# 144 instead of 128 tokens summed from gathered rows, with dense products 368 columns wide

### Which function is being tuned?

```python
def peer_ffn(h, w_query, sub_keys, u_tab, v_tab):
    ...
    s_top, i_top = lax.top_k(scores, PEER_TOPK)
    ...
    best_s, pos = lax.top_k(cand_s, PEER_TOPK)
    expert_idx = jnp.take_along_axis(cand_i, pos, axis=-1)
    gates = jax.nn.softmax(best_s, axis=-1)
    ...
    def one_block(args):
        h_blk, i_blk, g_blk = args
        u_sel = u_tab[i_blk]
        act = jax.nn.gelu(jnp.einsum('td,thkd->thk', h_blk, u_sel).astype(jnp.float32))
        w = (g_blk * act).astype(h.dtype)
        return jnp.einsum('thk,thkd->td', w, v_tab[i_blk])
```

### What was edited?

`TD` becomes 368: 16 tokens more are summed from gathered rows. Their 16 x 128 picks are packed as 16 further picks over 128 partitions: partition p holds token p % 16, and its group p // 16 selects which 16 of that token's 128 picks it holds (eight small DMAs pack them). The packed rows have two accumulators of their own; a product with the 128x16 matrix `sel` sums the eight groups, twice for each of eight chunks. The last matrix of gates is parked in steps of 28 tokens instead of 32.

```diff
@@ -41,11 +41,13 @@
 NB = T // P
 JG = 8
 NV = 6
-TD = T - P
+SX = 16
+NPICK = P + SX
+TD = T - NPICK
 NV_ROWS = 10
 COPY_FROM = 40
 
-ONCE = {"vecs": 16, "bsrow": 32, "x": 48, "cum": 64, "keys": 96}
+ONCE = {"vecs": 16, "bsrow": 32, "x": 48, "cum": 64, "keys": 96, "packed": 96 + 16 * (P // SX)}
 PICK_GROUP = 16
 LAG = 8
 SW = 2 * T + 2 * P
@@ -79,7 +81,7 @@
 LOW_EVERY = 17
 SPREAD_FROM = 14
 TURN_AT, SPREAD_AT, SPREADS = 44, 52, 2
-TDS, TG = 2 * P, 32
+TDS, TG = 2 * P, 28
 SPREAD_OF = [[n for n in range((TD - TDS) // 4) if n // SPREADS == j - SPREAD_AT] for j in range(PK)]
 HEAD_ORDER = [(0, 0), (0, 1), (0, 2), (0, 3), (0, 4), (1, 0), (0, 5), (1, 1), (0, 6), (1, 2), (0, 7), (1, 3), (1, 4),
               (1, 5), (1, 6), (1, 7)]
@@ -414,12 +416,13 @@
         abuf, gbuf = ar("abuf", B, NV, TD), ar("gbuf", B + NV * TD, NV, TD)
         ews, er = both("ews", B + 2 * NV * TD, NV, TD), ar("er", B + 4 * NV * TD, 2, TD)
 
-        accs, act_s, share_of = ar("accs", B + 10240, 2, D), *(ar(n, B + 12288 + k * P, 1, P)[:, 0, :] for k, n in
-                                                               enumerate(("act_s", "share_of")))
+        accs = [ar(f"accs{k}", at, 1, D)[:, 0, :] for k, at in enumerate((B + 10240, B + 11264, 4096, 5120))]
+        act_s, share_of = (ar(n, B + 12288 + k * NPICK, 1, NPICK)[:, 0, :] for k, n in enumerate(("act_s", "share_of")))
         vrow = [ar(f"vrow{k}", B + at, 1, D)[:, 0, :] for k, at in
                 enumerate([16400 + D * k for k in range(7)] + [13312 + D * k for k in range(3)])]
-        row_of, act_of = (ar(n, B + 26640 + k * P, 1, P, U32)[:, 0, :] for k, n in enumerate(("row_of", "act_of")))
-        gate_s = ar("gate_s", B + 26896, 1, P)[:, 0, :]
+        wanted = ar("wanted", B + 26640, 3, NPICK)
+        row_of, act_of, gate_s = wanted[:, 0, :].bitcast(U32), wanted[:, 1, :].bitcast(U32), wanted[:, 2, :]
+        sel = ar("sel", B + 26640 + 3 * NPICK, 1, SX)[:, 0, :]
 
         silu = ar("silu", B + 26000, KD, 2 * MA)
         a1, a2, gm = t3(sm(2 * KD), 2), sm(KD), sm(KD)
@@ -659,6 +662,12 @@
                     expert_out_tile(j + R - PK)
                 sp.wait_ge(S("ea_ready"), j + 1)
                 sp.dma_start(acts_d[j], ga4[:, j % 4, :]).then_inc(S(f"act_parked{j % 4}"), 16)
+                if j == SPREAD_AT + 10:
+                    sp.wait_ge(S("picks_ready"), NB + 1)
+                    for q in range(P // SX):
+                        at = slice(q * SX, (q + 1) * SX)
+                        sp.dma_start(wanted[at, :, P:NPICK], t3(picks[:, NB - 2, :], P)[P - SX:P, :, at])\
+                            .then_inc(S("once_loaded"), 16)
                 if j == GATES_AT:
                     for tb in range(2):
                         sp.wait_ge(S(f"scattered{tb}"), 16 * PK)
@@ -1086,9 +1095,12 @@
                     last = three(psum[:, 4 * half + c, 0:TD], whl(e, 4 * kk + c), ews, b % NV, b == 0, b == PK - 1)
                     if m == PK // 2 - 1 and kk == 1:
                         if half == 0 and c == 0:
-                            pe.wait_ge(S("rows_summed"), PK + 1)
+                            pe.wait_ge(S("rows_summed"), NPICK + 1)
                         dc = 4 * half + c
-                        last = nc.tensor.transpose(psum[:, dc, TD:T], accs[:, 0, dc * P:(dc + 1) * P], ident[:, :])
+                        at = slice(dc * P, (dc + 1) * P)
+                        for q in range(2):
+                            mm(psum[:, dc, TD:TD + SX], accs[2 + q][:, at], sel, q == 0, q == 1)
+                        last = nc.tensor.transpose(psum[:, dc, TD + SX:T], accs[0][:, at], ident[:, :])
                         if c < 3:
                             last.then_inc(S("out_summed"), 1)
                 last.then_inc(PE, 1)
@@ -2199,7 +2211,7 @@
                 ve.wait_ge(S("best_exp"), tb + 1)
                 link(v.tensor_reduce(gsum, t3(bexp, TOPK), AX, ALU.add))
                 link(v.reciprocal(grec, gsum))
-                to = gate_s if tb == NB - 1 else picks[:, tb, 2 * P:3 * P]
+                to = gate_s[:, 0:P] if tb == NB - 1 else picks[:, tb, 2 * P:3 * P]
                 link(TT(t3(to, TOPK), t3(bexp, TOPK), grec.unsqueeze(2).to_broadcast([P, PH, TOPK]), ALU.mult))
                 first, second = picks[:, tb, 0:P], picks[:, tb, P:2 * P]
                 if tb == NB - 2:
@@ -2210,9 +2222,9 @@
                     v.tensor_copy(first.bitcast(U32), fb).then_inc(S("picks_ready"), 1)
                 else:
                     link(STT(fa, second, float(P), first, ALU.mult, ALU.add))
-                    link(v.tensor_copy(row_of, fa))
+                    link(v.tensor_copy(row_of[:, 0:P], fa))
                     link(TS(fb, fa, float(T), token[:, tb:tb + 1], ALU.mult, ALU.add))
-                    v.tensor_copy(act_of, fb).then_inc(S("picks_ready"), 1)
+                    v.tensor_copy(act_of[:, 0:P], fb).then_inc(S("picks_ready"), 1)
             ve.wait_ge(S("one_col_ready"), 3)
             for tb in range(NB):
                 block_picks(tb, 1 if tb >= 2 else 0)
@@ -2247,6 +2259,12 @@
             lows_to(SPREAD_AT)
             ve.wait_ge(S("gates_zeroed"), 16 * 16)
             ve.wait_ge(S("picksT_ready"), 1)
+            first, second = picks[:, NB - 2, 0:P], picks[:, NB - 2, P:2 * P]
+            link(STT(fa, second, float(P), first, ALU.mult, ALU.add))
+            link(TS(fb, fa, float(T), token[:, NB - 2:NB - 1], ALU.mult, ALU.add))
+            link(v.tensor_copy(first.bitcast(U32), fa))
+            link(v.tensor_reduce(sel, ident[:, :].rearrange("p (q t) -> p t q", t=SX), AX, ALU.add))
+            v.tensor_copy(second.bitcast(U32), fb).then_inc(S("picks_ready"), 1)
             link(v.tensor_copy(picks_hi[:, 0:P], picksT[:, 2, 0:P]))
             link(TT(picksT[:, 2, 0:P], picksT[:, 2, 0:P], picks_hi[:, 0:P].bitcast(F32), ALU.subtract))
             for n in range((TD - TDS) // 4):
@@ -2277,8 +2295,8 @@
                     ve.wait_ge(S(f"acts_picked{n % 2}"), 16 * PICK_GROUP * (n // 2 + 1))
                     link(TT(share_of[:, at], act_s[:, at], gate_s[:, at], ALU.mult))
                 ve.wait_ge(S(f"rows_loaded{k // 2 % (NV_ROWS // 2)}"), 32 * (k // NV_ROWS + 1))
-                acc, by = accs[:, k % 2, :], share_of[:, k:k + 1]
-                if k < 2:
+                acc, by = accs[k % 2 + 2 * (k >= P)], share_of[:, k:k + 1]
+                if k % P < 2:
                     ins = TS(acc, vrow[k % NV_ROWS], by, None, ALU.mult)
                 else:
                     ve.wait_ge(S("rows_summed"), k - 1)
@@ -2301,12 +2319,12 @@
                     rest_half(k + 3)
                 if k + 4 < PK:
                     rest_of_gated(k + 4)
-                while added < PK and (added + 1) * (PK - LAG - 2) <= (k + 1 - LAG) * PK:
+                while added < NPICK and (added + 1) * (PK - LAG - 2) <= (k + 1 - LAG) * NPICK:
                     add_row(added)
                     added += 1
-            assert added == PK
-            ve.wait_ge(S("rows_summed"), PK)
-            TT(accs[:, 0, :], accs[:, 0, :], accs[:, 1, :], ALU.add).then_inc(S("rows_summed"), 1)
+            assert added == NPICK
+            ve.wait_ge(S("rows_summed"), NPICK)
+            TT(accs[0], accs[0], accs[1], ALU.add).then_inc(S("rows_summed"), 1)
             for dc in range(KD):
                 if dc % 4 == 3:
                     tile_used(ve, TILE[f"vo{PK - 2 + dc // 4}"])
@@ -2401,7 +2419,8 @@
                                          in_offset=bass.IndirectOffsetOnAxis(ap=act_of[:, k:k + 1], axis=0))\
                         .then_inc(S(f"acts_picked{n % 2}"), 16)
 
-            gp.wait_ge(S("picks_ready"), NB)
+            gp.wait_ge(S("picks_ready"), NB + 1)
+            gp.wait_ge(S("once_loaded"), ONCE["packed"])
             gp.wait_ge(S("rows_copied"), 16 * PK)
             gp.wait_ge(S("gates_staged"), (TD - TDS) // 4)
             for tb in range(2):
@@ -2413,8 +2432,8 @@
                 gp.wait_ge(S(f"act_parked{k}"), 16 * (PK // 4))
             for n in range(2):
                 pick_acts(n)
-            for k in range(NV_ROWS, PK):
-                if k % PICK_GROUP == 0 and k // PICK_GROUP + 1 < PK // PICK_GROUP:
+            for k in range(NV_ROWS, NPICK):
+                if k % PICK_GROUP == 0 and k // PICK_GROUP + 1 < NPICK // PICK_GROUP:
                     pick_acts(k // PICK_GROUP + 1)
                 pick_row(k)
 
```

### Where does the old version spend its time?

One profiled execution on the slowest core, in us unless ns is written; L12 is line 12 of the kernel. 1 busy time (PEld: TensorE's weight loads), 2 busy tenths in 40 slices (PEclk: granted clock), 3 DMA queues, 4 the chain that ended last, 5 costly groups with the idle time before them and its releaser, 6 DMA issues.

```text
span 3063.7 us, 36556 instructions
## 1 busy us (share of the span) xinstructions
PE 2969.0 (97%) x13699; PEld 2437.9 (80%) x13699; DVE 2001.5 (65%) x3378; ACT 1078.4 (35%) x1652; POOL 909.7 (30%) x598
## 2 busy tenths in 40 slices
PE   8999999999999989999999999999999979999999
PEld 7877787887877765676777887888888869999999
DVE  6678534447798879945764298978222226888787
ACT  4266232223323241223543323369222323333332
POOL 0000000003304100000000168787877144556651
PEclk9999999999999999999999999999999989999999
DMA  6156435554454455433137345669866637999895
GB/s 219 51 187 225 147 111 204 194 179 165 130 173 173 148 188 192 150 114 124 53 90 236 118 135 136 143 135 206 165 141 145 242 131 271 335 362 370 310 369 210
DMA packets 331088, 564.98 MB, mean 184 GB/s; under 512 B 128664, under 2 KB 185112, under 8 KB 330528
## 3 DMA queue, kind: packets, MB, share of 16 engines
q1 hardware_dynamic: 202016, 476.96, 46.0%
q0 software_dynamic: 59392, 67.34, 8.9%
q10 hardware_dynamic: 69504, 18.35, 3.0%
HBM read 489.51 MB, written 140.12 MB: 206 GB/s over the span
## 4 chain that ended last, share of the span: by engine, by line
PE 84%; DVE 9%; issue 3%; POOL 2%; ACT 2%; DMA 0%; ACTq 0%; DVEq 0%; POOLq 0%
PE psum L684 84%; DVE psum L1918 1%; POOL wl L2351 1%; POOL gates_scratch L2371 1%; DVE wl L1542 1%; ACT wh L1122 1%; DVE trig L1637 0%; DVE yb L1754 0%; DVE trig L1640 0%; DVE trig L1639 0%; DVE trig L1642 0%; DVE trigw L1641 0%; DVE trigw L1638 0%; DVE lb L1745 0%; DVE st L1995 0%
## 5 line engine op out<-in xcount | busy, mean ns | idle before, releaser
L1542 DVE TENSOR_TENSOR wl<-ring,wh 128x1024 fp32r<-128x1024 f32 (+2 forms) x424 | 500.8, 1184 | 812.3 <-ACT wh L1122 763.6
L684 PE MATMUL psum<-h_hi,wh 128*128 128x512 f32 x2144 | 855.9, 399 | 33.0 <-DVE h_lo L1686 13.2
L684 PE MATMUL psum<-h_hi,wl 128*128 128x512 f32 x2144 | 849.5, 396 | 0.0
L684 PE MATMUL psum<-h_lo,wh 128*128 128x512 f32 x2144 | 849.3, 396 | 0.0
L1122 ACT ACTIVATE wh<-ring 128x1024 fp32r<-128x1024 f32 (+2 forms) x492 | 504.6, 1028 | 606.3 <-PE psum L684 480.3
L684 PEld LDWEIGHTS psum<-h_hi,wh 128*128 128x128 f32 x2144 | 406.1, 189 | 137.5 <-issue 39.6
L2351 POOL TENSOR_TENSOR wl<-ring,wh 128x1024 fp32r<-128x1024 f32 x68 | 175.7, 2587 | 1101.8 <-ACT wh L1122 1101.8
L684 PEld LDWEIGHTS psum<-h_hi,wl 128*128 128x128 f32 x2144 | 405.8, 189 | 95.1
L684 PEld LDWEIGHTS psum<-h_lo,wh 128*128 128x128 f32 x2144 | 406.2, 189 | 90.8 <-issue 1.7
L2371 POOL DMA_INDIRECT gates_scratch<-picks x256 | 420.4, 1642 | 108.5 <-issue 85.7
L684 PE MATMUL psum<-ews_hi,wl 128*128 128x384 f32 x1024 | 350.2, 342 | 9.8 <-issue 9.7
(11 more groups left out here) (403 smaller groups left out, 3796.4 us busy)
## 6 DMA issues: line engine op xcount, KB each, us to landing
ring<-tables SPq DMA_DIRECT2D x256, 512.0 KB
rows_scratch<-tables SPq DMA_DIRECT2D x128, 512.0 KB, 5.1
acts_scratch<-ga SPq DMA_DIRECT2D x128, 256.0 KB
abuf<-acts_scratch SPq DMA_DIRECT2D x128, 192.0 KB
gbuf<-gates_scratch SPq DMA_DIRECT2D x128, 192.0 KB
ring<-w_up SPq DMA_DIRECT2D x44, 512.0 KB
ring<-w_modb SPq DMA_DIRECT2D x32, 512.0 KB
gates_scratch<-zeros SPq DMA_DIRECT2D x16, 1024.0 KB, 6.9
```

Of the source, the lines that this page charges most:

```text
L684: return nc.tensor.matmul(out, lhsT, rhs, start=first, stop=last, **kw)
L1542: TT(wl, slot(t, 0, size[t]), wh.bitcast(F32), ALU.subtract).then_inc(S("low_by_ve"), 1)
```

### How fast was the old version?

| | |
|---|---|
| time, median of 3 | 3065.29 us |
| profiled execution: time, span | 3065.69 us, 3063.7 us |
| busy: PE, PEld, DVE, ACT, POOL | 2969.0, 2437.9, 2001.5, 1078.4, 909.7 us |
| share of the chain that ended last: PE, DVE | 84%, 9% |
| DMA traffic | 564.98 MB, mean 184 GB/s |

### Did it help?

Slower: a run takes 1.7% more time than it did.

The change made the kernel slower. It takes 3120.34 us (median of 10 runs, 3113.01 to 3131.94) where the kernel before takes 3069.24 us (median of 10, 3053.42 to 3077.92); the ratio is 1.0169, 95% interval 1.0147 to 1.0191. The profiled execution took 3131.94 us, the slowest of the ten, so lengths read from its trace run up to 12 us above the median.

A forecast was written before the change was run, and what follows sets the result against it. TensorE was taken to bound the last 570 us or so: 20 to 21.5 us and 2 us saved, up to 4.8 added, about -18, with 3 us allowed for late rows; forecast 3050 us, 3036 to 3070 in 8 of 10 cases.

The forecast's parts named there:

- the sum: Output stage, TensorE: narrower products, dropped spread steps and added 16-column products together, about -18 us if the rows keep up.
- four steps of the gate products: Four spread steps, each of four 256-column products, are no longer needed, which saves 2 us.
- the supply of rows: Last stage: gathered rows must arrive every 3.3 us instead of 3.9, GpSimd needing about 3.1; 3 us allowed for losses.
- The strongest way to slower: At each of nine bursts of sixteen activation gathers rows run dry, seven more losses, about 3095 us; chance of slower 0.20.
- The stretch of the kernel before at 2840 us: Stretch with 76 products instead of 116, taken to show that a missed supply of rows costs about 7 us.
- price of 7 us for each dry burst: Loss assumed each time rows run dry, about 7 us, read from one stretch with 76 products instead of 116.
- the worth of the narrower products: Last stage: 3,072 dense products go from 384 to 368 columns, each 6.4 to 7.0 ns shorter, saving 20 to 21.5 us.
- The products with the matrix `sel`: Sixteen 16-column products at the end, each at most a transpose's 0.297 us, cost up to 4.8 us.
- The doubt about bandwidth: Last stage: bytes per time grow by 8% where the DMA share is already 0.93, so rows might not keep up.

### Why was the prediction wrong?

The forecast was 3050 us, faster; measured were 3120.34 us, 1.69% slower.

**The main cause was not in the sum: the parking of the gates.** The change cuts the last matrix of gates into pieces of 28 tokens instead of 32, since 112 tokens are parked instead of 128. The prediction saw only that four steps of the gate products go (`spread`), worth 2 us, and put the transfer at nothing without a word on it. A row of gates is 1,472 bytes, still a multiple of 64, but with pieces of 112 bytes the starts no longer are. The pieces now lie at changing offsets within 64 bytes (0, 48, 32 and 16), and a written packet takes 31.8 ns on average instead of 15.7. In the profiled execution VectorE waits 50.1 us for a parking buffer and TensorE 41.7 us behind it; the fourth transfer holds ScalarE 17.4 us in its issue, and TensorE 7.2 us behind that; the stage of the input products is 793.6 us long instead of 736.8. With pieces of 32 tokens put back alone, the ratio to the kernel before falls from 1.0169 to 1.0043, about 39 us, and neither wait for the parking is left. The kernel before, with nothing but its gate rows moved to 396 tokens apart so that its 128-byte pieces lie at such offsets, becomes 1.49% slower (about 46 us), with the same two waits (40.8 and 29.8 us) and 33.2 ns a packet. So the offset is the cause, and it was shown from both sides.

The Trainium skill, page "DMA: Bandwidth & Descriptors", section "Specifications", says that below 512 bytes the DMA engines do a read-modify-write; the trace neither shows nor denies that. By itself it would not tell the kernels apart: pieces of 128 bytes lie under that line as much as those of 112, and they differ by a factor of two with their offset (15.7 and 33.2 ns). The same page, section "How a descriptor splits into AXI transactions", says that the first transaction of a descriptor that does not start on a multiple of 256 bytes starts at the multiple below, and that the bytes before the start are fetched unused. It speaks of bytes fetched; whether it is meant for written pieces too, the page does not say. That the start address costs time agrees with the trace; that 256 bytes is the boundary does not, for these writes: pieces on multiples of 64 bytes, most of them off 256, took 18.1 ns.

**The second cause was seen, but priced far too low: the supply of rows.** The prediction allowed 3 us for rows that come late. Measured with pieces of 32 tokens put back: with the sixteen packed rows left out (their tokens' expert sums are then missing) the kernel takes 3036.24 us, with them 3069.40, so they cost 33 us. The mechanism is the burst: GpSimd issues sixteen activation gathers in a row, and meanwhile no row. In the kernel after, VectorE once stood still for 12.67 us with its ten buffers empty. With the activation gathers issued one before each row gather, same work and same bytes, the wait of VectorE for rows falls from 58.8 us to 0.2 us and the time to 3032.67 us. Put together in shares of the kernel before: -0.63% for the narrower products, +1.06% for the sixteen rows, +1.26% for the parking, 1.69% in all.

**The strongest way to slower, as it was stated, had the right mechanism for the smaller part.** It said that the rows would run dry at nine bursts and the time be 3095 us, 45 us above the forecast and 30 above the kernel before. With pieces of 32 tokens put back, this mechanism is alone; the kernel then stays at 1.0043 of the kernel before, about 13 us, and by itself it does not explain the 51 us. The code issues seven of the nine bursts while rows are being added, and the rows ran dry seven times.

**One row was misread.** The stretch of the kernel before at 2840 us, with 76 products instead of 116, was taken for a missed supply of rows. But VectorE's idle time before adding rows was 0.2 us in all of that kernel. In the timeline TensorE did not stand behind another engine either: from 2844.8 to 2849.2 us it started 10 products where its pace just before makes 25, with gaps that the profile puts down to no wait, and from 2849.2 to 2857 us it started 22, at a granted clock of 0.53 and 0.61, near the lower of its two levels. ScalarE meanwhile waited for something that the profile cannot place ("remote"); by the code it can be the load of a tile of the table:

```profile
2851.49 1.06 ACT L1122 ACTIVATE wh<-ring 128x1024 fp32r<-128x1024 f32 x1 [10.77 <-remote]
```

So the price of 7 us for each dry burst came from a stall of another kind; that seven of them come near the 33 to 37 us that the dry rows were measured to cost is luck. This stall, too, lies at the end of a burst of activation gathers (2824 to 2847 us), and with the gathers in turn there is none like it from 2600 to 3000 us. What slows TensorE in it, and whether the burst is the reason, was not tried and stays open.

**What was right: the worth of the narrower products.** In undisturbed windows 596 products start in 100 us instead of 570, 0.1678 us each instead of 0.1754. That is 7.6 ns, where 6.4 to 7.0 were forecast (the counts it names give 6.7 to 7.0; the 6.4 does not come out of them), and 23 us for 3,072 products. The products with the matrix `sel`, which sum the packed rows' eight groups, cost 4.6 us of TensorE, where up to 4.8 were allowed, though the profile counts 32 of them and not sixteen. Without the packed rows' gathers the kernel was 0.63% [0.41, 0.86] (19 us) faster than before, beside a sum of 18 us. The doubt about bandwidth did not come true: with the gathers in turn 385 GB/s were moved over 100 us in which TensorE never stopped.

### What carries over to other kernels?

When a size changes, look also at the small transfers whose addresses are made from it: here pieces that no longer start on multiples of 64 bytes doubled the packet time of a write that had been hidden, and its double buffer then stopped VectorE and TensorE. An engine that feeds a short ring of buffers from one queue should mix its kinds of work; its mean load (here about 80%) says nothing about whether the ring outlasts its longest burst. A stall should be followed to the engine that waited, and to what it waited for, before it is given a cause and a price.

### What did the runs show that was not expected?

Written packets of 128 bytes in one queue took 15.7 ns on multiples of 128 bytes, 18.1 ns on multiples of 64 (a quarter of those packets were 64 bytes long), and 33.2 ns where three of four lay off 64. Whether a multiple of 32 bytes would do, and whether it costs that neighbouring pieces share a block of 64 bytes or that a piece starts inside one, was not tried.

The kernel with the gathers in turn is faster than the kernel before by 0.78% [0.61, 0.94], 19 to 29 us. The narrower products' 23 us, less 4.6 for the products with `sel` and with 2 for the four steps that go, make about 20, so the interval leaves open whether there is more. The kernel before has stalls at 2580 and 2840 us that have no counterpart from 2560 to 3000 us with the gathers in turn; how much the same order of gathers would give it was not measured.
